# A mixture of experts: the first item's down projection placed ahead of the second item's gate, and the token gather cut in pieces

## The chip, the cores and the metric

The kernel runs on one core of one Trainium2 chip. The metric is the time of one execution on the device, in microseconds (us), as the median of several runs. Engines are named TensorE (PE in the profile; PEld is its weight loading), VectorE (DVE), ScalarE (ACT), GpSimd (POOL) and SyncE (SP), which here issues the transfers of weights.

## What is computed

A backbone of two layers over 256 latent and 256 context tokens of width 1024. Each layer mixes tokens (a state-space half and a convolution half) and then channels; layer 0 has a dense SwiGLU, layer 1 a mixture of 8 experts, of which each token takes two. Everything is float32. The change is in the mixture alone:

```python
logits = h @ w_router + b_router
top_v, top_i = lax.top_k(logits, 2)
gates = sum(one_hot(top_i, 8) * softmax(top_v)[..., None], axis=-2)
for e in range(8):                      # widths 1024 -> 2816 -> 1024
    out += gates[:, e:e+1] * ((silu(h @ w_gate[e]) * (h @ w_up[e])) @ w_down[e])
```

The weights of the eight experts are 277 MB in HBM, and each is read once.

## The kernel before

**Tokens.** The router's result places every token in slots of the experts, which are ranked by how many tokens they have: 640 slots, 128 for rank 0, 96 for ranks 1 to 3, 64 for ranks 4 to 6, 32 for rank 7 (L122). Rank 1 is set beforehand to expert 0, so that its weights can be loaded before the ranking is known. TensorE gathers: for each of 8 chunks k of 128 channels it multiplies the token rows with a selection matrix `Sel`, in two matmuls (two halves of 128 tokens), and ScalarE scales the result from the banks into `xg` (L1109). The first gather takes the 96 slots of rank 1 alone; the rest, 544 columns of each chunk, is `gather_rest` (L1724).

**Items.** The experts' hidden width of 2816 is cut into chunks of 1024, 1024 and 768. An item is one expert's chunk (L1912): gate (8 row tiles in 4 blocks of weights), up (4 blocks) and down (4 or 3 blocks). Items alternate between the experts of a pair of ranks: (1, 4), (0, 6), (2, 5), (3, 7); so item 0 is rank 1, item 1 rank 4, item 2 rank 1, item 3 rank 4. Ranks 1 to 3 have 32-column tiles side by side in the array (a block is some 2.6 us on TensorE), ranks 4 to 6 are light, with 64-column tiles, and rank 0 is heavy, with full tiles. Between gate, up and down: ScalarE applies silu to the gate (`silu_done`), VectorE multiplies with up (`h_ready`), TensorE turns the product (`turn_h`, L1752, one or two parts through one bank, with a copy by ScalarE behind each), and `project_out` (L1822) multiplies with down.

**Order on TensorE.** For each item i: its gate, into which the turns of item i-1 are put behind single blocks; then the down of item i-1; then its up. Item 0 is special: gate, then `gather_rest`, which is all 8 chunks in one piece, then up, then `turn_gates` (L1742): the 16 tiles of the gate values `Sg` turned through four banks. Item 1 starts when ScalarE has copied all of that (`moved`).

**Weights.** SyncE issues one transfer for each block, in the order of use, in one queue (`load`, L629). A table written ahead (L483 to L507) gives each block its place: a ring of 10 places in `arena`, one in `norms`, and one in `Sg` (a part of `work`), which is used by blocks from number `LATE_FROM` = 20 on. A block waits for the block that stood in its place to be used (`block_used`). The first one to take `Sg` waits besides until the gates are turned (L631): `sp.wait_ge(sem("gates_turned"), 4 * ph + 4)`. A wait in this queue holds all loads behind it. Transfers of item 1 wait for `ranked`, as the expert's number is read from memory there.

Of the kernel before, what the change touches and what calls it, by code (L numbers as in the profile page):

```python
# [12 lines left out]
P = 128  # L13
HP = 64
# [9 lines left out]
def hybrid_backbone(nc, x, c, ctx_in, c_ctx, w_ada, b_ada, g_pre_mix, g_post_mix, g_pre_ffn, g_post_ffn, w_in,  # L24
# [27 lines left out]
    with ExitStack() as stack:  # L52
# [74 lines left out]
        FIRST = slice(SLOT0[SET_AT], SLOT0[SET_AT + 1])  # L127
        xg = view(0, [KC, NSLOTS], "k s")
# [264 lines left out]
        ALONE = NI - 1  # L393
        SPREADS = 4 * NH + 4
# [75 lines left out]
        for i in range(NI):  # L470
            sizes += [rows_per_block(i) * (FE if tiny(i) else 1024)] * blocks_in(i)
            gate_end.append(len(sizes))
            if i:
                sizes += [2 * D] * (width(i - 1) // 256)
                down_end.append(len(sizes))
            sizes += [rows_per_block(i) * (FE if tiny(i) else 1024)] * blocks_in(i)
            up_end.append(len(sizes))
            n_parts += parts(i)
            turned.append(n_parts)
# [4 lines left out]
        LATE_FROM = 20  # L484
# [50 lines left out]
        MOVED = 2 * KC + 4  # L535
# [33 lines left out]
        def _(sp):  # L569
# [54 lines left out]
            def experts(ph, by_rank):  # L624
# [4 lines left out]
                def load(n, src, order):  # L629
# [3 lines left out]
                    if ph == 0 and after[m] < 0 and places[m][0] != "Sg":  # L633
                        at_ = places[m][1] if places[m][0] == "arena" else ARENA
                        if at_ < SLOT:
                            sp.wait_ge(sem("glu_done1"), MC)
                        elif at_ < 4 * SLOT:
                            sp.wait_ge(sem("y_done5"), 4 if at_ < 2 * SLOT else KC)
# [22 lines left out]
                for i in range(NI):  # L661
# [71 lines left out]
        def _(act):  # L733
# [373 lines left out]
            def experts(ph):  # L1107
# [6 lines left out]
                for k in range(KC):  # L1114
                    act.wait_ge(sem("gathered"), 2 * KC * ph + 4 * (k // 4) + 4)
# [6 lines left out]
                def copy_rest():  # L1122
                    for k in range(KC):
                        act.wait_ge(sem("gathered"), 2 * KC * ph + KC + k + 1)
                        b = 4 + 2 * (k % 2)
                        tokens_in(k, slice(FIRST.stop, NSLOTS), ps[:, b, 0:NSLOTS - FIRST.stop])
                        tokens_in(k, slice(0, FIRST.start), ps[:, b + 1, 0:FIRST.start]).then_inc(sem("moved"), 1)
                    for i in range(4):
                        act.wait_ge(sem("gates_turned"), 4 * ph + i + 1)
                        act.activation(Gt[:, 4 * (i // 2):4 * (i // 2) + 4, P * (i % 2):P * (i % 2) + P],  # L1130
                                       ps[:, 4 + i, :].rearrange("p (r s) -> p r s", r=4), ACT.Copy).then_inc(sem("moved"), 1)
# [41 lines left out]
                for i in range(NI):  # L1173
                    if i:
                        copy_turned(i - 1)
                    act.wait_ge(sem("block_used"), b0 + gate_end[i])
# [4 lines left out]
                    if i == 0:  # L1181
                        copy_rest()
# [31 lines left out]
        def _(pe):  # L1214
# [490 lines left out]
            def experts(ph):  # L1705
# [18 lines left out]
                def gather_rest():  # L1724

                    pe.wait_ge(sem("selected"), 4 if ph == 0 else 6)
                    for k in range(KC):
                        if k >= 2:
                            pe.wait_ge(sem("moved"), MOVED * ph + KC + k - 1)
                        elif k:  # L1730
                            pe.wait_ge(sem("arow_copied"), 1)
                        else:
                            pe.wait_ge(sem("moved"), MOVED * ph + KC)
                            pe.wait_ge(sem("routed"), 1)
                        b = 4 + 2 * (k % 2)
                        for o, slots in ((ps[:, b, 0:NSLOTS - FIRST.stop], slice(FIRST.stop, NSLOTS)),
                                         (ps[:, b + 1, 0:FIRST.start], slice(0, FIRST.start))):
                            for tt in range(2):
                                last = mm(o, ftok[:, tt, P * k:P * k + P], Sel[:, tt, slots], tt == 0, tt == 1)
                        last.then_inc(sem("gathered"), 1)  # L1740

                def turn_gates():  # L1742

                    pe.wait_ge(sem("moved"), MOVED * ph + 2 * KC)

                    pe.wait_ge(sem("gates_ready"), 2 * (ph + 1))
                    for i in range(4):
                        for j in range(4):
                            last = turn(ps[:, 4 + i, P * j:P * j + P], Sg[:, i % 2, 4 * (i // 2) + j, :])
                        last.then_inc(sem("gates_turned"), 1)  # L1750
# [13 lines left out]
                def project_in(n, i, bank, between):  # L1764
# [26 lines left out]
                    for d in range(KC // 2):  # L1791
                        pe.wait_ge(block_in(n), landed_at(n))
                        if i == 0 and bank == 0:

                            pe.wait_ge(sem("moved"), MOVED * ph + 2 * d + 2)
# [116 lines left out]
                for i in range(NI):  # L1912
# [15 lines left out]
                    if i == 1:  # L1928
                        pe.wait_ge(sem("moved"), MOVED * (ph + 1))
                    n = project_in(n, i, 0, turn_last)  # L1930
                    if i:
# [3 lines left out]
                    if i == 0:  # L1935
                        gather_rest()
# [924 lines left out]
```

## Time and profile before

| | |
|---|---|
| median of 3 runs | 1707.41 us (1706.74 to 1707.84) |
| the profiled execution | 1706.43 us |
| its span, first to last instruction | 1704.7 us |
| TensorE / VectorE / ScalarE busy | 1617.2 / 648.0 / 358.9 us |
| SyncE's transfers | 391.23 MB, 62.9% of 16 DMA engines' span |
| expert stage (first gather to the end) | from 1009 us |

The page's rows on busy time give one digit of busy tenths for each fortieth of the span. TensorE's busy time counts matmuls that are pipelined, so a busy TensorE is not one at its peak. Starts in a timeline are more exact than lengths, since the ends of matmuls are modelled. Rows of one line are kept apart by tile and shape: in the expert stage `arena,work` are weights and gathered tokens, `work,apad` a gather, `ident,work` a turn.

### The profile page before, as it was taken

The page shows a single profiled execution, that of the slowest core. Times are in us where ns is not written, and L with a number is a line of the kernel's source. Part 1 is how long each engine was busy: PE and PEld are TensorE (multiplying, and loading weights), DVE is VectorE, ACT ScalarE, POOL GpSimd, SP SyncE. Part 2 cuts the span into 40 slices and gives each one's busy share as a digit, 9 for nine tenths or more (in the row PEclk, how much of TensorE's full clock was granted, in tenths as well). Part 3 has the DMA queues.
Part 4 walks back from the last instruction along what each step waited for, and adds up shares of the span by engine and source line. Part 5 has one row for each costly group of instructions (what it writes and reads, how often), then busy time and mean ns, then how long its engine had stood idle before and what let it go on. Part 6 is the DMA issues. An engine that isn't in the chain of part 4 may idle for free.

```text
span 1704.7 us, 25772 instructions
## 1 busy us (share of the span) xinstructions
PE 1617.2 (95%) x10896; PEld 926.5 (54%) x10896; DVE 648.0 (38%) x1532; ACT 358.9 (21%) x791; POOL 75.0 (4%) x148
## 2 busy tenths in 40 slices
PE   6999999999999999998997989999999999999985
PEld 2665447778888864444775754334434433343432
DVE  4987973755454511408589362000100010001001
ACT  4334452320111100003656343000100000000001
POOL 2210100000000030000011010000000000000000
PEclk9999999989999999999999989999999999999996
DMA  8513643534433243226144566999999999999997
GB/s 314 162 14 112 239 111 97 148 99 129 119 99 99 57 80 93 68 99 247 50 125 106 142 234 255 414 409 407 412 415 396 390 412 413 409 406 410 403 421 286
DMA packets 181843, 396.35 MB, mean 233 GB/s; under 512 B 34243, under 2 KB 104491, under 8 KB 164570
## 3 DMA queue, kind: packets, MB, share of 16 engines
q1 hardware_dynamic: 176352, 391.23, 62.9%
q0 software_dynamic: 4112, 3.34, 1.2%
q8 instruction: 88, 1.44, 0.3%
q10 hardware_dynamic: 1258, 0.07, 0.0%
q14 instruction: 33, 0.27, 0.0%
HBM read 389.36 MB, written 1.05 MB: 229 GB/s over the span
## 4 chain that ended last, share of the span: by engine, by line
PE 88%; DMA 5%; DVE 3%; ACT 2%; issue 1%; ACTq 0%; DVEq 0%; SPq 0%
PE ps L1216 85%; PE ps L1219 3%; DMA arena<-in_moe_w_up_dram 3%; DMA arena<-in_moe_w_down_dram 2%; DMA arena<-in_w_in_dram 1%; DVE norms L2223 0%; ACT dg L806 0%; DVE arena L2240 0%; ACT work L797 0%; ACT work L798 0%; DVE hT L2245 0%; ACT work L974 0%; DVE arena L2500 0%; ACT hT L757 0%; DVE norms L2289 0%
## 5 line engine op out<-in xcount | busy, mean ns | idle before, releaser
L1216 PE MATMUL ps<-arena,work 128*32 128x256 f32 (+6 forms) x4484 | 587.7, 484 | 17.3 <-DMA arena<-in_moe_w_down_dram 8.2
L1216 PEld LDWEIGHTS ps<-arena,work 128*32 128x32 f32 (+2 forms) x4484 | 262.4, 125 | 320.4 <-issue 247.7
L1216 PE MATMUL ps<-arena 128*128 128x256 f32 (+1 forms) x992 | 288.9, 445 | 6.8 <-DMA arena<-in_w_in_dram 3.9
L1216 PEld LDWEIGHTS ps<-arena 128*128 128x128 f32 x992 | 202.5, 206 | 82.9 <-issue 48.6
L1216 PE MATMUL ps<-work,arena 128*128 128x256 f32 (+2 forms) x784 | 242.4, 467 | 1.3 <-DVE work L2614 1.3
L1216 PE MATMUL ps<-work 128*64 128x64 f32 (+11 forms) x2356 | 229.1, 331 | 12.4 <-DVE work L2579 6.7
L2782 DVE TENSOR_TENSOR work<-work,ps 128x768 f32<-128x768 f32 (+4 forms) x26 | 18.6, 727 | 483.4 <-PE ps L1216 483.4
L1216 PEld LDWEIGHTS ps<-work 128*64 128x64 f32 (+5 forms) x2356 | 158.5, 151 | 76.3 <-issue 60.6
L1216 PEld LDWEIGHTS ps<-work,arena 128*128 128x128 f32 (+1 forms) x784 | 140.7, 190 | 94.1 <-issue 83.1
L1142 ACT ACTIVATE work<-ps 128x512 f32<-128x512 f32 (+3 forms) x35 | 17.7, 506 | 457.2 <-PE ps L1219 457.2
L1216 PE MATMUL ps<-apad,dg 64*64 64x512 f32 (+1 forms) x384 | 67.5, 490 | 9.1 <-ACT dg L806 6.1
L1219 PE MATMUL ps<-ident,work 128*128 128x128 f32 (+4 forms) x360 | 54.0, 287 | 17.5 <-DMA work<-in_conv_b_dram 9.8
L1219 PEld LDWEIGHTS ps<-ident,work 128*128 128x128 f32 (+4 forms) x360 | 42.1, 153 | 47.1 <-issue 30.2
L1216 PE MATMUL ps<-arena,dg 64*64 64x492 f32 (+15 forms) x360 | 61.7, 481 | 0.2 <-ACT dg L806 0.2
L1216 PE MATMUL ps<-norms,work 128*32 128x256 f32 (+5 forms) x392 | 55.2, 502 | 0.0
L806 ACT ACTIVATE dg<-arena,cwT 128x64 f32<-128x64 f32 x186 | 49.1, 339 | 14.5 <-PE ps L1216 14.4
L1088 ACT ACTIVATE norms<-ps 128x256 f32<-128x256 f32 x44 | 16.8, 383 | 162.5 <-PE ps L1216 162.5
L2257 DVE COPY arena<-ps 128x512 f32<-128x512 f32 x8 | 5.5, 692 | 117.5 <-PE ps L1216 100.0
L2572 DVE TENSOR_TENSOR norms<-ps,norms 128x256 f32<-128x256 f32 x44 | 18.7, 425 | 76.4 <-PE ps L1216 76.3
L1216 PE MATMUL ps<-arena,sc 128*32 128x512 f32 x368 | 43.6, 598 | 1.1 <-ACT hT L757 1.1
L1216 PE MATMUL ps<-norms,ones 128*128 128x512 f32 (+1 forms) x68 | 32.8, 591 | 9.9 <-ACT norms L849 4.1
L1216 PEld LDWEIGHTS ps<-apad,dg 64*64 64x64 f32 x384 | 25.0, 132 | 23.1 <-issue 11.8
(395 smaller groups left out, 1192.8 us busy)
## 6 DMA issues: line engine op xcount, KB each, us to landing
arena<-in_moe_w_down_dram SPq DMA_DIRECT2D x65, 1024.0 KB, 14.6
arena<-in_moe_w_up_dram SPq DMA_DIRECT2D x54, 1024.0 KB, 14.3
arena<-in_w_ada_dram SPq DMA_DIRECT2D x23, 2048.0 KB
arena<-in_moe_w_gate_dram SPq DMA_DIRECT2D x45, 1024.0 KB, 13.0
arena<-in_moe_w_up_dram SPq DMA_DIRECT2D x27, 768.0 KB, 14.5
arena<-in_moe_w_gate_dram SPq DMA_DIRECT2D x22, 768.0 KB, 14.8
norms<-in_moe_w_down_dram SPq DMA_DIRECT2D x13, 1024.0 KB, 15.6
arena<-in_w_in_dram SPq DMA_DIRECT2D x6, 2048.0 KB
```

The source lines that it names most:

```text
L806: act.activation(dgs[:, i % 8, :], eye2, ACT.Copy, scale=cwT[:, m, l * CW + ORDER[k]:l * CW + ORDER[k] + 1])\
L1088: act.activation(carried(b, i), product(n), ACT.Copy).then_inc(sem("ffn_t"), 1)
L1142: act.activation(hTs[:, t:t + nt, 0:rows], ps[:, 4, 0:P * nt].rearrange("p (t s) -> p t s", t=nt)[:, :, 0:rows], ACT.Copy).then_inc(sem("h ...
L1216: return pe.matmul(o, lhs, rhs, start=start, stop=stop)
L1219: return pe.transpose(o, i, ident[0:n, 0:n])
L2257: dve.tensor_copy(y(m, cs), ps[:, m % 4, cs]).then_inc(sem(f"y_copied{n}"), 1)
L2572: tt_(out, a, of, ALU.add).then_inc(sem("ffn_c"), 1)
L2782: last = tt_(o, o, ps[rows, 2:4, :].rearrange("p b n -> p (b n)")[:, at_:at_ + n], ALU.mult)
```

## The change

In words: (1) down of item 0 stands behind item 0's up, ahead of item 1's gate, in the queue and on TensorE. (2) The gather of the remaining slots is cut by expert and by slice: `gather_next` takes the 64 slots of rank 4, in banks 4 and 5, behind the second block of item 0's up; the other 480 slots of a chunk (three slices, one bank) are `gather_rest(k)`: chunks 0 and 1 around the turns of item 0, chunks 2 to 5 behind the gate blocks of item 1, chunks 6 and 7 behind its first two up blocks. (3) `turn_gates(i)` is cut in four groups of 4 tiles, which stand behind the four gate blocks of item 3. ScalarE's copies follow that order. (4) `LATE_FROM` is 40 instead of 20.

```diff
+        NEXT = slice(SLOT0[NH], SLOT0[NH + 1])
+        REST = (slice(0, FIRST.start), slice(FIRST.stop, NEXT.start), slice(NEXT.stop, NSLOTS))
...
+        GATES_AT = 3
...
-            if i:
+            if i > 1:
                 sizes += [2 * D] * (width(i - 1) // 256)
...
+            if i == 0:
+                sizes += [2 * D] * (width(i) // 256)
...
-        LATE_FROM = 20
+        LATE_FROM = 40
...
-                    if ph == 0 and after[m] < 0 and places[m][0] != "Sg":
-                        at_ = places[m][1] if places[m][0] == "arena" else ARENA
+                    if ph == 0 and after[m] < 0 and places[m][0] == "norms":
+                        sp.wait_ge(sem("r_tok"), 1)
+                    elif ph == 0 and after[m] < 0 and places[m][0] == "arena":
+                        at_ = places[m][1]
...
-                    if i:
+                    if i > 1:
                         n = load_down(n, i - 1)
                     n = load_in(n, i, moe_up)
+                    if i == 0:
+                        n = load_down(n, i)
...
+                    if i == 1:
+                        for k in range(2, 6):
+                            copy_rest(k)
+                    elif i == GATES_AT:
+                        copy_gates()
                     act.wait_ge(sem("block_used"), b0 + gate_end[i])
...
                     if i == 0:
-                        copy_rest()
+                        copy_next()
+                        copy_turned(i)
+                        for k in range(2):
+                            copy_rest(k)
+                    elif i == 1:
+                        for k in range(6, KC):
+                            copy_rest(k)
...
-                def gather_rest():
+                def gather_next():
 
                     pe.wait_ge(sem("selected"), 4 if ph == 0 else 6)
+                    pe.wait_ge(sem("routed"), 1)
+                    pe.wait_ge(sem("arow_copied"), 1)
                     for k in range(KC):
...
+                        at_ = HP * (k % 4)
+                        for tt in range(2):
+                            last = mm(ps[:, 4 + k // 4, at_:at_ + HP], ftok[:, tt, P * k:P * k + P], Sel[:, tt, NEXT],
+                                      tt == 0, tt == 1)
                         last.then_inc(sem("gathered"), 1)
...
+                def gather_rest(k):
+
+                    if k >= 2:
+                        pe.wait_ge(sem("moved"), MOVED * ph + 2 * KC + k - 1)
+                    for slots, at_ in zip(REST, REST_AT):
+                        for tt in range(2):
+                            last = mm(ps[:, 1 + 2 * (k % 2), at_:at_ + slots.stop - slots.start],
+                                      ftok[:, tt, P * k:P * k + P], Sel[:, tt, slots], tt == 0, tt == 1)
+                    last.then_inc(sem("gathered"), 1)
+
+                def turn_gates(i):
+
+                    if i == 0:
+                        pe.wait_ge(sem("gates_ready"), 2 * (ph + 1))
+                    if i >= 2:
+                        pe.wait_ge(sem("moved"), MOVED * ph + 3 * KC + i - 1)
+                    for j in range(4):
+                        last = turn(ps[:, 1 + 2 * (i % 2), P * j:P * j + P], Sg[:, i % 2, 4 * (i // 2) + j, :])
+                    last.then_inc(sem("gates_turned"), 1)
...
                     def turn_last(d):
-                        if i and d < 2 and d >= 2 - parts(i - 1):
+                        if i > 1 and d < 2 and d >= 2 - parts(i - 1):
                             turn_h(i - 1, d - 2 + parts(i - 1))
+                        if i == 1:
+                            gather_rest(2 + d)
+                        elif i == GATES_AT:
+                            turn_gates(d)
 
                     def spread_last(d):
+                        if i == 0 and d == 1:
+                            gather_next()
+                        elif i == 1 and d < 2:
+                            gather_rest(6 + d)
...
                     if i == 0:
-                        turn_gates()
+                        pe.wait_ge(sem("silu_done"), i0 + 1)
+                        gather_rest(0)
+                        pe.wait_ge(sem("moved"), MOVED * ph + KC + 4)
+                        for j in range(parts(i)):
+                            turn_h(i, j)
+                        gather_rest(1)
+                        n = project_out(n, i)
```

The order on TensorE behind the last two blocks of item 0's up (32x512 and 32x256), before; 64x512 is a light block (item 1's gate), `ident` a turn:

```order
L1216 MATMUL ps<-arena,work 32x512 x8
L1216 MATMUL ps<-arena,work 32x256 x8
L1219 MATMUL ps<-ident,work 128x128 x16
L1216 MATMUL ps<-arena,work 64x512 x4
L1219 MATMUL ps<-ident,work 128x128 x4
L1216 MATMUL ps<-arena,work 64x512 x4
L1219 MATMUL ps<-ident,work 128x128 x2
```

And now, from the second to the fourth block of item 0's up and on to its down, with the gathers named `work,apad`:

```order
L1245 MATMUL ps<-arena,work 32x256 x8
L1245 MATMUL ps<-work,apad 128x64 x16
L1245 MATMUL ps<-arena,work 32x512 x8
L1245 MATMUL ps<-arena,work 32x256 x8
L1245 MATMUL ps<-arena,work 32x512 x8
L1245 MATMUL ps<-arena,work 32x256 x8
L1245 MATMUL ps<-work,apad 128x128 x2
L1245 MATMUL ps<-work,apad 128x192 x2
L1245 MATMUL ps<-work,apad 128x160 x2
L1248 MATMUL ps<-ident,work 128x128 x6
L1245 MATMUL ps<-work,apad 128x128 x2
```

The gates' 16 turns are gone from here, a narrow gather stands inside up, and the first item's six turns stand between two chunks of the rest gather, ahead of down. The gate of item 3 reads now as follows (before, its second and third place held 4 and 2 turns, and the others none):

```order
L1245 MATMUL ps<-norms,work 64x512 x4
L1248 MATMUL ps<-ident,work 128x128 x8
L1245 MATMUL ps<-arena,work 64x512 x4
L1248 MATMUL ps<-ident,work 128x128 x6
L1245 MATMUL ps<-arena,work 64x512 x4
L1248 MATMUL ps<-ident,work 128x128 x4
L1245 MATMUL ps<-arena,work 64x512 x4
L1248 MATMUL ps<-ident,work 128x128 x4
```

Four groups of gate turns have come in, the last of them behind the last gate block. In SyncE's queue, with what each load waits for, the first load into `Sg` (shown as `work`) stood before right behind item 1's up:

```order
L643 DMA arena<-in_moe_w_down_dram 128x2048 [waits block_used] x4
L643 DMA arena<-in_moe_w_up_dram 128x2x1024 [waits block_used] x4
L643 DMA work<-in_moe_w_gate_dram 128x2x1024 [waits block_used,gates_turned]
L643 DMA arena<-in_moe_w_gate_dram 128x2x1024 [waits block_used]
L643 DMA norms<-in_moe_w_gate_dram 128x2x1024 [waits block_used]
```

Now it stands at the first up block of item 3, behind the down of item 2:

```order
L652 DMA arena<-in_moe_w_down_dram 128x2048 [waits block_used] x4
L652 DMA work<-in_moe_w_up_dram 128x2x1024 [waits block_used,gates_turned]
L652 DMA arena<-in_moe_w_up_dram 128x2x1024 [waits block_used] x3
L652 DMA norms<-in_moe_w_gate_dram 128x2x768 [waits block_used]
L652 DMA arena<-in_moe_w_gate_dram 128x2x768 [waits block_used] x3
```

The wait for the gates' turns has moved from block 20 to block 40 of the queue.

## Rows read from the trace of the kernel before

**Rows 1.** The page, part 2: DMA's busy tenths in 40 slices of 42.6 us.
```profile
DMA  8513643534433243226144566999999999999997
```

**Rows 2.** Busy time by stretch: columns in the first line.
```profile
core 0: us, PE busy (x) PEld busy (x) DVE busy (x) ACT busy (x) POOL busy (x), PEclk, DMA share, GB/s
1009.00:1015.80 6.80, 6.67 (x31) 6.70 (x32) 5.81 (x28) 2.52 (x6) 0.00 (x0) 0.50 0.39 123
...
1034.00:1045.00 11.00, 11.00 (x78) 6.21 (x80) 0.00 (x0) 5.23 (x10) 0.00 (x0) 1.00 0.01 1
...
1060.00:1320.00 260.00, 260.00 (x1526) 103.83 (x1523) 12.46 (x18) 15.57 (x28) 0.00 (x0) 1.00 1.02 409
1320.00:1332.00 12.00, 12.00 (x48) 4.83 (x48) 0.00 (x0) 0.81 (x1) 0.00 (x0) 1.00 0.98 341
1332.00:1600.00 268.00, 268.00 (x2405) 104.68 (x2406) 17.24 (x25) 17.84 (x34) 0.00 (x0) 1.00 1.02 410
```

**Rows 3.** TensorE's waits, 1016.5 to 1612; after "..." 1612 to 1694: us, times, longest.
```profile
PE ps L1216 <- issue: 0.9, 1, 0.9
...
PE ps L1216 <- DMA arena<-in_moe_w_down_dram: 8.2, 9, 2.3
```

**Rows 4.** The chain that ended last, 1600 to 1704.7: start, us, what.
```profile
1664.76 26.24 DMA arena<-in_moe_w_down_dram
```

**Rows 5.** SyncE's issues in order of time: start, us, line, transfer, count.
```profile
1057.19 0.42 SPq L643 DMA_DIRECT2D work<-in_moe_w_gate_dram  x1
...
1075.61 5.52 SPq L643 DMA_DIRECT2D arena<-in_moe_w_up_dram  x4
...
1101.79 8.11 SPq L643 DMA_DIRECT2D arena<-in_moe_w_up_dram  x4
...
1117.93 0.37 SPq L643 DMA_DIRECT2D arena<-in_moe_w_gate_dram  x1
...
1130.26 5.52 SPq L643 DMA_DIRECT2D arena<-in_moe_w_up_dram  x4
```

**Rows 6.** Time to landing (last figure, us) of the issues at 1044.28, 1079.05, 1101.79.
```profile
arena<-in_moe_w_down_dram SPq DMA_DIRECT2D x1, 1024.0 KB, 4.7
...
arena<-in_moe_w_up_dram SPq DMA_DIRECT2D x1, 1024.0 KB, 11.9
...
arena<-in_moe_w_up_dram SPq DMA_DIRECT2D x1, 1024.0 KB, 14.4
```

**Rows 7.** Timeline, first gather to second gate: start, us, engine, line, operation.
```profile
1009.13 6.98 PE L1216 MATMUL ps<-work,apad 128*128 128x96 f32 x32 [0.89 <-DVE work L2659]
...
1026.49 15.01 PE L1216 MATMUL ps<-work,apad 128*128 128x416 f32 x64
...
1041.43 10.53 PE L1216 MATMUL ps<-arena,work 128*32 128x512 f32 x128
...
1051.89 1.97 PE L1219 MATMUL ps<-ident,work 128*128 128x128 f32 x16
...
1052.59 2.07 ACT L1130 ACTIVATE work<-ps 128x512 f32<-128x512 f32 x4 [10.00 <-PE ps L1219]
1054.68 1.69 ACT L1134 ACTIVATE work<-work 32x256 f32<-32x256 f32 x4
...
1054.75 1.94 PE L1216 MATMUL ps<-arena,work 128*64 128x512 f32 x8 [0.89 <-issue]
...
1056.62 0.74 PE L1219 MATMUL ps<-ident,work 128*128 128x128 f32 x4
...
1057.29 1.94 PE L1216 MATMUL ps<-arena,work 128*64 128x512 f32 x8
...
1057.40 0.60 ACT L1142 ACTIVATE work<-ps 128x512 f32<-128x512 f32 x1 [1.03 <-PE ps L1219]
...
1059.59 1.94 PE L1216 MATMUL ps<-norms,work 128*64 128x512 f32 x8
```

More of the change, by code:

```diff
@@ L127, in hybrid_backbone @@
         FIRST = slice(SLOT0[SET_AT], SLOT0[SET_AT + 1])
+        NEXT = slice(SLOT0[NH], SLOT0[NH + 1])
+        REST = (slice(0, FIRST.start), slice(FIRST.stop, NEXT.start), slice(NEXT.stop, NSLOTS))
+        REST_AT = (0, FIRST.start, FIRST.start + NEXT.start - FIRST.stop)
         xg = view(0, [KC, NSLOTS], "k s")
@@ L477, in hybrid_backbone @@
             up_end.append(len(sizes))
+            if i == 0:
+                sizes += [2 * D] * (width(i) // 256)
+                down_end.append(len(sizes))
             n_parts += parts(i)
@@ L532, in quarter_of @@
             return v.rearrange("p (k t) -> p k t", t=S)
-        MOVED = 2 * KC + 4
+        MOVED = 3 * KC + 4
         def end_sum(q):
@@ L1120, in experts, with copy_next, copy_rest, copy_gates @@
                     act.activation(arow.rearrange("p (b n) -> p b n", b=2), ps[:, 6:8, :], ACT.Copy).then_inc(sem("arow_copied"), 1)
-                def copy_rest():
+                def copy_next():
                     for k in range(KC):
[L1124 to L1127, printed above, removed]
+                        act.wait_ge(sem("gathered"), 3 * KC * ph + KC + 4 * (k // 4) + 4)
+                        at_ = HP * (k % 4)
+                        tokens_in(k, NEXT, ps[:, 4 + k // 4, at_:at_ + HP]).then_inc(sem("moved"), 1)
+                def copy_rest(k):
+                    act.wait_ge(sem("gathered"), 3 * KC * ph + 2 * KC + k + 1)
+                    for slots, at_ in zip(REST, REST_AT):
+                        last = tokens_in(k, slots, ps[:, 1 + 2 * (k % 2), at_:at_ + slots.stop - slots.start])
+                    last.then_inc(sem("moved"), 1)
+                def copy_gates():
                     for i in range(4):
@@ L1130, in copy_rest @@
                         act.activation(Gt[:, 4 * (i // 2):4 * (i // 2) + 4, P * (i % 2):P * (i % 2) + P],
-                                       ps[:, 4 + i, :].rearrange("p (r s) -> p r s", r=4), ACT.Copy).then_inc(sem("moved"), 1)
+                                       ps[:, 1 + 2 * (i % 2), :].rearrange("p (r s) -> p r s", r=4), ACT.Copy).then_inc(sem("moved"), 1)
                     act.wait_ge(sem("moved"), MOVED * ph + MOVED)
@@ L1722, in experts @@
                     last.then_inc(sem("gathered"), 1)
-                def gather_rest():
+                def gather_next():
                     pe.wait_ge(sem("selected"), 4 if ph == 0 else 6)
+                    pe.wait_ge(sem("routed"), 1)
+                    pe.wait_ge(sem("arow_copied"), 1)
                     for k in range(KC):
[L1728 to L1739, printed above, removed]
-                        last.then_inc(sem("gathered"), 1)
@@ L1742, in turn_gates @@
[L1742 to L1750, printed above, removed]
+                        at_ = HP * (k % 4)
+                        for tt in range(2):
+                            last = mm(ps[:, 4 + k // 4, at_:at_ + HP], ftok[:, tt, P * k:P * k + P], Sel[:, tt, NEXT],
+                                      tt == 0, tt == 1)
@@ L1792, in project_in @@
                         pe.wait_ge(block_in(n), landed_at(n))
-                        if i == 0 and bank == 0:
-                            pe.wait_ge(sem("moved"), MOVED * ph + 2 * d + 2)
+                        if i < 2 and bank == 0:
+                            pe.wait_ge(sem("moved"), MOVED * ph + KC * i + max(2 * d + 2, 4 * i))
                         b = wblock(n)
@@ L1926, in spread_last @@
                             carry(d - 4)
-                    if i == 1:
+                    if i == 2:
+                        pe.wait_ge(sem("moved"), MOVED * ph + 3 * KC - 1)
+                    elif i == GATES_AT + 1:
                         pe.wait_ge(sem("moved"), MOVED * (ph + 1))
                     n = project_in(n, i, 0, turn_last)
-                    if i:
+                    if i > 1:
                         n = project_out(n, i - 1)
```

11 lines of the change are left out of this document (6 added, 5 removed).

## The prediction

> **What bounds the kernel now.** I read the page first: its DMA digits stand at 9 from about 1065 us (slice 25 of 42.6 us) to the last slice but one [rows 1]. TensorE is busy there too, so the question is which of the two sets the end. The windows answer for the queue: it moves 409 to 410 GB/s from 1060 to 1600, with one sag to 341 GB/s between 1320 and 1332, and it is empty from 1034 to 1045 [rows 2]. The waits answer for TensorE: from 1016.5 to 1612 it waited once, 0.9 us, and not for weights; after 1612 it waits for weights [rows 3]. The chain ends accordingly, with 26.24 us of DMA up to 1691.0 and then a tail [rows 4]. So TensorE is never short of weights for 596 us, but the last weights land when the queue has moved them, and the queue runs at its rate from 1060 on: **the end is the moment the queue got going, plus the bytes, plus what the queue loses later**. It loses in one place, the sag, where the buffers are full and it waits for TensorE to free them.
>
> I number the weight blocks (1 MB, 768 KB in each pair's last chunk) from 0 in the order in which SP issues them. Before: 0 to 3 gate and 4 to 7 up of the first item, 8 to 11 gate of the second, 12 to 15 down of the first. Now: down is 8 to 11, the second gate 12 to 15. From 16 on both kernels have one order; 28 to 31 are up of item 2, 32 to 35 gate of item 3, 36 to 39 down of item 2, 40 to 43 up of item 3. Block 15 was issued at 1044.28, when block 4 was used up, and landed 4.7 us later: what one block takes on an idle queue. Block 40 was issued at 1101.79 and landed 14.4 us later, at 1116.2, behind others [rows 5, 6].
>
> **The change, part by part.** *1. The hole at 1034.* Today TensorE gathers from 1026.49 to 1041.43 [rows 7] and uses up no block, so the queue stands still for want of a buffer. Afterwards up follows gate at once, and blocks 4 to 7 are freed from 1029 on. The queue then goes at TensorE's pace until the second item's up blocks. Before, block 30 was issued at 1079.05 and landed 11.9 us later, at 1091.0 [rows 6]. Afterwards it waits for block 19 (11 buffers), used at 1080.8 today (the last of four issues from 1075.61 on) [rows 5] and 1.6 us later by point 2; on a nearly idle queue it lands 4.7 us after that, at 1087.1: a lead of some 4 us.
>
> *2. More work on TensorE.* Removed, from start to start: the gather, 14.94 us (1026.49 to 1041.43); the gates' turns, 2.86 us (1051.89 to 1054.75, 0.89 of it idle); the first item's two turns inside the second's gate. A light block takes 1.72 us (four issues, each released by one, in 5.52 us of which the last 0.37 is the issue itself: 5.15/3) [rows 5]; with four transposes behind it 2.54 (1054.75 to 1057.29), with two 2.30 (to 1059.59) [rows 7]. That is 0.82 and 0.58: 0.12 for a transpose and 0.34 fixed, for breaking into tiled blocks. Sum removed: 14.94 + 2.86 + 1.40 = 19.2 us.
> Added: a gather's column costs 14.94 us / (8 chunks x 2 x 544 columns) = 1.716 ns. The rest gather has 8 x 2 x 480 = 7680 columns, 13.2 us. Six of its chunks go behind single blocks: 6 x 0.34 = 2.0. The other two stand with the first item's six transposes between up and down: 0.34 + 6 x 0.12, and a wait, because the second turn needs the bank that ScalarE copies first: that copy ends 1.38 us after the first turn's start (1056.62 to 1057.40 + 0.60) [rows 7], of which 0.48 are turns, so 1.0 us with hand-over. The narrow gather for the second item (16 matmuls of 64 columns) has no row. By columns it would be 1.8 us. The nearest row is the first gather, 96 columns wide: 6.98 us for 16, 0.43 each, at a granted clock of 0.50 (1.2 GHz), where its columns give 0.33 [rows 2, 7]; so its weight loads paced it, and at full clock 16 x 0.216 = 3.45 us. I take this, plus 0.34. The gates' 16 transposes at item 3 take 1.97 again, with 0.5 for breaking in (two of the four groups ride on turns that stand there already). Two changes of tile shape fewer give back 0.3. Sum added: 13.2 + 2.0 + 2.1 + 3.8 + 2.5 - 0.3 = 23.3 us. **TensorE is 4.1 us later** from item 3 on; 2.4 if the narrow gather's loads hide, 5.5 if each of nine breaks costs 0.5. Without the gates it is 1.6 until item 3.
> The Trainium skill's page "TensorE: Matmul & The Clock Gate" (What happens when you issue a matmul, step by step) says that TensorE pulls weight loads ahead of running matmuls; by that alone the narrow gather would cost its columns, and the whole sum would be 1.7 us smaller. The first gather's 0.43 us speaks against it here.
>
> *3. A wait in SP's queue.* This decides. The spare buffer Sg holds the gates until they are turned, so its first load waits for the fourth group of turns. Today that load is block 20; the turns are over at 1053.9, and it was issued at 1057.19 when its place in the queue came [rows 5, 7]. Afterwards the table gives Sg from block 40 on, and the turns stand behind the four gate blocks of item 3, the last group behind block 35. Block 35 is used at 1117.93 today (the issue that it releases) [rows 5]; afterwards the fourth group ends 4.1 us later, at 1122.0. Block 40 could go when block 28 is used (1101.79 today) but stands until 1122.0, **and every later load is queued behind it on SP**. Block 39 has landed by then (28 used at 1103.4, + 4.7 = 1108.1), so the queue is dry for some 14 us. Block 40 lands at 1122.0 + 4.7 = 1126.7 instead of 1116.2: +10.5 us. TensorE does not feel it at once: it has blocks 36 to 39 in hand, as many as the first up takes 10.53 us for [rows 7], until 1132.
>
> *4. What becomes of the 10.5 us.* From block 40 to the end the queue is at its rate already [rows 2], so it can't catch up, except in the sag: with the queue 10.5 us late and TensorE 4.1, buffers are free there. The sag cost 12 us x (409 - 341)/409 = 2.0 us. Left: 10.5 - 2.0 = **+8.5 us**.
>
> *5. Costed at nothing.* Loads 8 to 10 no longer stand behind the ranking, but block 11 waits for block 0 as before. One buffer less for blocks 20 to 39: they land over 10 us ahead of use. ScalarE's gate copies (2.07 + 1.69 us) [rows 7] now stand ahead of item 3's silu; VectorE needs it only with item 3's up, after four down and four up blocks, 17 us. The rest gather's copies ahead of the second item's silu hide behind its up blocks, 7 us. If that cover went, TensorE would wait under 4 us, and it isn't the bound there.
>
> The sum: the profiled execution took 1706.43 us (span 1704.7); + 8.5 = 1714.9. The median of the runs shown is 0.98 above that execution: **1715.9 us**.
>
> **Rivals.** *A: faster.* The wait passes at once, TensorE's extra work is hidden, and the queue's lead of point 1 reaches the end: 1707.4 - 4 = 1703.4. Its place is block 40; it decides where the gates are turned before block 28 is used. For it speaks that the hole is real. Against it: the order puts the turns behind block 35, and the sag shows TensorE's lateness reaching the queue. The Trainium skill's page "Perfetto Trace Analysis" (Optimization Strategy) says that a kernel with several regimes may gain from interleaving them, which is what is done here with gather and weights; by that rule the time would be this rival's.
> *B: TensorE decides.* The wait costs nothing, but TensorE is 4.1 us later and the sag grows, since there it releases each load: 1711.5, less what the sag absorbs, down to 1709.5.
> *C: it doesn't do what it says*: stall and lead cancel, 1707.4. For that the turns would have to end near 1111.5 (1116.2 - 4.7), 10 us before what the sum gives.
>
> **How the numbers follow.** Forecast 0.86, A 0.05, B 0.06, C 0.03. The forecast's own bounds: the stall from 8.8 (narrow gather by columns) to 11.9 (breaks at 0.5), the recovery from 3 (with the slow start after the sag) to 0 (it comes back elsewhere): +5.8 to +11.9, that is 1713.2 to 1719.3. The range, 1712.5 to 1719.3, adds a little for the run; the rivals lie outside. A measurement tells 0.2% (3.4 us) from no change. Faster 0.05; same, C and half of B, 0.06; slower 0.89.
>
> **What would show it.** Right: SP's issue of item 3's first up block (into work, line 652) standing until 1121 to 1123, released by TensorE, with the DMA at nothing for over 10 us before; no sag at 1320; the last landing near 1699.5. Wrong: that issue follows its neighbour at once, or the fourth group of turns ends before 1112. If TensorE at item 3 is not 3 to 5 us later, point 2 is mis-sized, and the stall with it, one for one.

## The result, and the profile after

The changed kernel takes 1715.16 us in the median of 6 runs (1711.62 to 1716.72), the kernel before 1707.08 (1703.15 to 1708.34): ratio 1.0048, 95% interval 1.0036 to 1.006, so it is slower by 8.1 us, or 0.5%. The forecast was 1715.9. The profiled execution has a span of 1713.6 us (before 1704.7).

Two executions reach the expert stage at slightly different times, before any edit can act. The first gather starts at 1010.66 here and at 1009.13 before [rows 7], so 1.5 us of any later difference come from ahead of the change. Below, "net" means with that start taken off, for every run by its own first gather. Single runs of one kernel lie up to 9.6 us apart, those of the kernel before in two groups (near 1703 us at a mean granted clock of 0.985 and near 1707.5 at 0.981, its trace being of the second and none kept of the first), so sizes are read from the traces and verdicts from the ratios.

The page's DMA digits of the changed kernel (40 slices of 42.8 us, counted from 1) answer to [rows 1]: slices 24 and 25 (985 to 1071 us) have risen from 6 and 6 to 7 and 8, and slice 27 (1114 to 1157 us) has fallen from 9 to 7.

```profile
DMA  8503642535433252226144478979999999999997
```

Busy time by stretch, with the columns of [rows 2]:

```profile
core 0: us, PE busy (x) PEld busy (x) DVE busy (x) ACT busy (x) POOL busy (x), PEclk, DMA share, GB/s
1034.00:1045.00 11.00, 10.63 (x108) 7.05 (x106) 1.87 (x2) 2.92 (x9) 0.00 (x0) 1.00 0.74 274
...
1060.00:1103.00 43.00, 43.00 (x304) 20.36 (x307) 0.69 (x1) 9.32 (x21) 0.00 (x0) 1.00 0.92 336
1103.00:1115.50 12.50, 12.50 (x142) 5.15 (x134) 0.95 (x1) 0.38 (x1) 0.00 (x0) 1.00 0.84 350
1115.50:1123.20 7.70, 7.70 (x43) 3.06 (x46) 0.00 (x0) 2.18 (x5) 0.00 (x0) 1.00 0.00 0
1320.00:1332.00 12.00, 12.00 (x44) 6.75 (x42) 0.69 (x1) 1.05 (x2) 0.00 (x0) 1.00 1.02 401
```

The hole at 1034 is filled (274 GB/s in place of 1), though the stretches beside it have thinned (260 in place of 358 from 1016 to 1034, 266 in place of 322 from 1045 to 1060). The sag at 1320 is gone (401 in place of 341), and there is a new hole of 7.7 us with nothing at all at 1115.5 to 1123.2. SyncE's issues, and its waits from 1095 to 1140 (us, times, longest), tell who made it; they answer to [rows 5]:

```profile
1098.69 6.50 SPq L652 DMA_DIRECT2D arena<-in_moe_w_down_dram  x4
1123.20 0.39 SPq L652 DMA_DIRECT2D work<-in_moe_w_up_dram  x1
1123.70 1.84 SPq L652 DMA_DIRECT2D arena<-in_moe_w_up_dram  x3
```

```profile
SPq L652 <- PE ps L1248: 17.9, 1, 17.9
```

SyncE stood 17.9 us, once, for a transpose of TensorE (L1248), at the load into `work`, that is `Sg`. The three loads behind it go within 2 us: their buffers had long been free. TensorE's timeline, with the narrow gather, the first item's turns, and the gates' turns at item 3 (columns as in [rows 7]):

```profile
1010.66 7.03 PE L1245 MATMUL ps<-work,apad 128*128 128x96 f32 x32 [0.89 <-DVE work L2708]
...
1033.24 3.79 PE L1245 MATMUL ps<-work,apad 128*128 128x64 f32 x32
1036.96 5.37 PE L1245 MATMUL ps<-arena,work 128*32 128x512 f32 x64
...
1044.00 0.63 PE L1248 MATMUL ps<-ident,work 128*128 128x128 f32 x4
1045.40 0.48 PE L1248 MATMUL ps<-ident,work 128*128 128x128 f32 x2 [0.78 <-ACT work L1160]
1045.72 1.81 PE L1245 MATMUL ps<-work,apad 128*128 128x128 f32 x12
...
1114.34 1.18 PE L1248 MATMUL ps<-ident,work 128*128 128x128 f32 x8
...
1117.32 0.94 PE L1248 MATMUL ps<-ident,work 128*128 128x128 f32 x6
...
1120.06 0.65 PE L1248 MATMUL ps<-ident,work 128*128 128x128 f32 x4
...
1122.52 0.66 PE L1248 MATMUL ps<-ident,work 128*128 128x128 f32 x4
1123.10 10.53 PE L1245 MATMUL ps<-arena,work 128*32 128x512 f32 x128
```

The last group ends at 1123.18 and SyncE issues at 1123.20. Down of item 2 starts at 1123.10, where it started at 1117.93 [rows 5]: 5.2 us later, 3.6 net. Time to landing of three issues, at 1083.84 (block 30), 1104.87 (block 39) and 1123.20 (block 40), answering to [rows 6]:

```profile
arena<-in_moe_w_up_dram SPq DMA_DIRECT2D x1, 1024.0 KB, 7.1
...
arena<-in_moe_w_down_dram SPq DMA_DIRECT2D x1, 1024.0 KB, 10.6
...
work<-in_moe_w_up_dram SPq DMA_DIRECT2D x1, 1024.0 KB, 5.6
```

Block 40 lands at 1128.8 where it landed at 1116.2: +12.6, net +11.1. The chain that ended last finishes as in [rows 4], but with the last landing at 1674.82 + 26.22 = 1701.0 (before 1691.0): +10.0, net +8.5. What follows that landing took 12.6 us (before 13.7), so the span grew by 8.9.

```profile
1674.82 26.22 DMA arena<-in_moe_w_down_dram
```

TensorE's waits between 1130 and 1612 (us, times, longest) are new; before there were none for weights [rows 3]:

```profile
PE ps L1245 <- DMA arena<-in_moe_w_down_dram: 1.4, 2, 1.0
PE ps L1245 <- DMA arena<-in_moe_w_up_dram: 1.4, 3, 0.7
PE ps L1245 <- DMA arena<-in_moe_w_gate_dram: 1.1, 1, 1.1
```

### The profile page after: what moved, and what is told of

The parts are those of the page before. It is cut to its first block, busy times and chain, and to the rows that moved or that the text cites. A ratio compares the mean times of both kernels' runs of the same rounds, so it can differ in the third digit from the quotient of the medians.

```text
span 1713.6 us, 25919 instructions
## 1 busy us (share of the span) xinstructions
PE 1623.0 (95%) x10960; PEld 932.9 (54%) x10960; DVE 647.6 (38%) x1532; ACT 363.2 (21%) x807; POOL 75.3 (4%) x148
## 4 chain that ended last, share of the span: by engine, by line
PE 87%; DMA 6%; DVE 3%; ACT 3%; issue 1%; ACTq 0%; SPq 0%; DVEq 0%
PE ps L1245 84%; DMA arena<-in_moe_w_up_dram 4%; PE ps L1248 3%; DMA arena<-in_moe_w_down_dram 2%; DMA arena<-in_moe_w_gate_dram 1%; DVE norms L2272 0%; ACT dg L817 0%; DVE arena L2289 0%; ACT work L808 0%; ACT work L809 0%; DVE hT L2294 0%; ACT work L985 0%; DVE arena L2549 0%; ACT arena L942 0%; DVE norms L2338 0%
## 5 line engine op out<-in xcount | busy, mean ns | idle before, releaser
L1245 PE MATMUL ps<-arena,work 128*32 128x256 f32 (+6 forms) x4528 | 597.0, 485 | 19.5 <-DMA arena<-in_moe_w_down_dram 8.8
L1245 PE MATMUL ps<-work 128*64 128x64 f32 (+12 forms) x2284 | 219.1, 321 | 12.3 <-DVE work L2628 6.7
L1245 PEld LDWEIGHTS ps<-work 128*64 128x64 f32 (+6 forms) x2284 | 155.1, 151 | 72.1 <-issue 57.5
L1248 PE MATMUL ps<-ident,work 128*128 128x128 f32 (+4 forms) x360 | 54.0, 286 | 18.4 <-DMA work<-in_conv_b_dram 9.9
L1248 PEld LDWEIGHTS ps<-ident,work 128*128 128x128 f32 (+4 forms) x360 | 42.0, 153 | 47.8 <-issue 29.9
L1245 PE MATMUL ps<-norms,work 128*32 128x256 f32 (+6 forms) x420 | 53.3, 497 | 0.0
```

The costliest lines, as they stand in the source:

```text
L1245: return pe.matmul(o, lhs, rhs, start=start, stop=stop)
L1248: return pe.transpose(o, i, ident[0:n, 0:n])
```

## The experiments

Three theories stood open, since all of them fit a time of 1715. The stall of SyncE's queue makes the loss; or TensorE's extra work does; or the new order of blocks and the buffer less do. The table has the medians, each beside the kernel before on the same chip, and the last landing of the profiled run, net against that of before.

| kernel | median us | before, same chip | ratio, 95% interval | last landing, net |
|---|---|---|---|---|
| changed | 1715.16 | 1707.08 | 1.0048 (1.0036 to 1.006) | +8.5 |
| no_stall | 1710.47 | 1705.97 | 1.0025 (1.0014 to 1.0037) | +4.0 |
| stall_alone | 1714.51 | 1705.97 | 1.0054 (1.0037 to 1.0071) | +8.0 |
| half_gather | 1704.45 | 1705.97 | 0.9981 (0.9967 to 0.9996) | -2.5 |
| gates_alone | 1709.69 | 1705.97 | 1.0018 (1.0006 to 1.0031) | +4.2 |
| whole_gather | 1707.25 | 1706.17 | 0.9999 (0.9986 to 1.0012) | +0.1 |
| warm_before | 1700.95 | 1706.17 | 0.9971 (0.996 to 0.9983) | -5.2 |
| warm_after | 1704.25 | 1706.17 | 0.9992 (0.9981 to 1.0003) | -1.6 |
| warm_changed | 1710.55 | 1706.36 | 1.003 (1.0017 to 1.0042) | +3.6 |
| warm_whole | 1700.95 | 1706.36 | 0.9977 (0.9965 to 0.9989) | -6.0 |

For the four with extra matmuls, which stand ahead of the first gather, the start is that of the first load of weights (0.1 us early, 0.1 late, 1.5 late and 0.1 early).

**The stall taken away (no_stall).** The changed kernel with

```diff
-        LATE_FROM = 40
+        LATE_FROM = 48
```

> The changed kernel with the spare buffer Sg taken up from block 48 on instead of 40, so that SP never waits for the gates' turns; TensorE's work is unchanged. Theory (the stall is most of the loss): item 3's first up block is issued at the use of block 29, about 1108.9, the queue has no dry stretch at 1115, and what is left is TensorE's 3.7 us of extra work, which the full buffers at 1320 to 1332 pass on to the queue: +3 to +4 us on the kernel before. Rival 1 (the stall is harmless; the split gather or the new order costs the time by itself): +7 us or more. Rival 2 (without the stall the lead from the closed hole reaches the end): 3 to 4 us faster than before.

Measured +4.5 us in the median, a little over the 3 to 4 expected, and +4.0 net at the last landing. SyncE issues block 40 at 1107.13 (expected 1108.9), released by a block's use, and the queue is full where it was empty; the sag is back. An issue row and two windows of this kernel, as above:

```profile
1107.13 5.53 SPq L652 DMA_DIRECT2D arena<-in_moe_w_up_dram  x3
```

```profile
1115.50:1123.20 7.70, 7.70 (x42) 2.96 (x42) 0.00 (x0) 2.27 (x5) 0.00 (x0) 1.00 1.02 408
1320.00:1332.00 12.00, 12.00 (x49) 5.96 (x49) 0.00 (x0) 1.41 (x2) 0.00 (x0) 1.00 0.99 344
```

So the stall is worth 4.5 us in the trace (3.6 in the medians) over what is left without it, and what is left is TensorE's lateness: down of item 2 starts at 1122.78, 3.6 us late net, and the end 4.0. Rival 1 falls (+7 or more), and so does rival 2: there is no lead. Block 40 lands 11.8 us after its issue, at 1118.9, which is 1.5 us net behind before, not ahead of it.

**The stall put into the kernel before (stall_alone).**

```diff
-                        sp.wait_ge(sem("block_used"), ph * n_blocks + after[m] + 1)
+                        sp.wait_ge(sem("block_used"), ph * n_blocks + (36 if m == 40 else after[m]) + 1)
```

> The kernel before with one wait more: SP holds the load of block 40 until block 36 is used (1120.65 in the trace of before, against 1121.6 for the changed kernel, its start 1.6 us later taken off). TensorE's work and every order stay as before. Theory (the stall alone makes the loss): block 40 lands at 1120.7 + 5.6 = 1126.3, +10 us; 2 us of it come back at the sag, which is gone; +8 us at the end. Rival 1 (the queue makes a dry stretch good, or the split costs the time): less than +3 us.

Measured +8.5 us in the median, +8.0 at the last landing (1672.46 + 26.54 = 1699.0). Block 40 lands 5.0 us after its issue, at 1125.7: +9.5 (expected +10). Issue and windows of this kernel:

```profile
1120.69 2.29 SPq L643 DMA_DIRECT2D arena<-in_moe_w_up_dram  x4
```

```profile
1115.50:1123.20 7.70, 7.70 (x80) 2.81 (x80) 0.00 (x0) 0.60 (x1) 0.00 (x0) 1.00 0.16 36
1320.00:1332.00 12.00, 12.00 (x46) 6.29 (x45) 0.00 (x0) 1.41 (x2) 0.00 (x0) 1.00 1.03 401
```

One wait with nothing else changed gives a loss as large as the whole change. The costs of the two experiments (4.0 without the stall, 8.0 with it alone) don't add up to 12, but to 8.5 in the changed kernel. That fits the later of the two counting, since TensorE's lateness and the stall delay the same queue.

**TensorE made earlier (half_gather).** This kernel leaves out half of the rest gather (the first 128 tokens' matmul of each pair):

```diff
-        LATE_FROM = 40
+        LATE_FROM = 48
...
-                        for tt in range(2):
-                            last = mm(ps[:, 1 + 2 * (k % 2), at_:at_ + slots.stop - slots.start],
-                                      ftok[:, tt, P * k:P * k + P], Sel[:, tt, slots], tt == 0, tt == 1)
+                        last = mm(ps[:, 1 + 2 * (k % 2), at_:at_ + slots.stop - slots.start],
+                                  ftok[:, 1, P * k:P * k + P], Sel[:, 1, slots])
```

> As no_stall, with one part of the computation left out: the rest gather runs over the second 128 tokens only, one matmul in place of two for each chunk and slice, which takes 6.6 us of TensorE's work away (half of 13.2); all else stays. Theory (without the stall, TensorE's lateness at the sag decides): TensorE is 2.9 us earlier than before from item 2 on, and the end is 2 to 4 us before that of the kernel before; against no_stall it moves by about the 6.6 us taken away. Rival 1 (the new order costs the time wherever TensorE is): as no_stall, within 2 us.

Measured -1.5 us in the median and -2.5 net at the last landing; against no_stall 6.0 in the median and 6.5 in the trace, for the 6.6 us taken away. The end moves with TensorE one for one, with the new order in place. The order of the blocks costs nothing by itself.

**The gates' turns alone (gates_alone).** In the kernel before, `turn_gates` is cut in four and put behind item 3's gate blocks, as in the changed kernel:

```diff
-        LATE_FROM = 20
+        LATE_FROM = 40
...
+                        if i == 3:
+                            turn_gates(d)
...
-                    if i == 0:
-                        turn_gates()
```

> The kernel before with only the gates' turns moved to item 3's gate blocks and Sg taken up from block 40, as the changed kernel has it; gather, down blocks and order as before. Theory (the stall lasts until the turns end, one for one with TensorE): 2.3 to 2.9 us are taken from TensorE early and 2.1 to 2.5 put back at item 3, so the fourth group ends near 1118, 3.6 us sooner than in the changed kernel; block 40 lands at 1123.5, +7.4; less 2 at the sag, +5 to +6 us. Rival 1 (the split gather and order cost the time, the wait nothing): within 1 us of before.

Measured +3.7 us in the median, +4.2 net at the last landing: less than expected, and far from the rival's nothing. TensorE's last group and SyncE's issue, in this kernel:

```profile
1117.63 0.66 PE L1223 MATMUL ps<-ident,work 128*128 128x128 f32 x4
1118.22 7.08 PE L1220 MATMUL ps<-arena,work 128*32 128x512 f32 x80
```

```profile
1118.32 0.39 SPq L643 DMA_DIRECT2D work<-in_moe_w_up_dram  x1
```

SyncE goes 0.03 us after the last turn (1117.63 + 0.66), and block 40 lands 5.2 us later, at 1123.5: +6.3 net (expected +7.4). TensorE is 0.75 us ahead of before there, not 0.2, and SyncE went 0.7 us sooner than expected. From block 40 on the 2 us that were expected to come back came back (2.1, of which the sag gave the most), so the miss is the stall's size, not its kind: a stall that ends sooner costs less.

**The gather in whole chunks, the order kept (whole_gather).** `gather_next` and the pieces are gone; two whole chunks stand among the first item's turns and six behind its down (the core of the edit):

```diff
-        LATE_FROM = 40
+        LATE_FROM = 48
...
-                        if i == 0 and d == 1:
-                            gather_next()
-                        elif i == 1 and d < 2:
-                            gather_rest(6 + d)
...
-                        for j in range(parts(i)):
-                            turn_h(i, j)
+                        turn_h(i, 0)
                         gather_rest(1)
+                        turn_h(i, 1)
                         n = project_out(n, i)
+                        for k in range(2, KC):
+                            gather_rest(k)
```

> The changed kernel with the gather in one piece again: the order of the blocks (down of the first item ahead of the second gate) stays, Sg is taken from block 48 on as in no_stall, but there is no narrow gather and no chunk behind a single block; two chunks of the whole 544 columns stand between up and down, where they cover the first item's turns, and six behind the down blocks. Theory (the new order costs nothing, the pieces of the gather are what makes TensorE late, and its lateness is what no_stall still loses): TensorE at item 3 is 0.5 us earlier to 0.5 us later than in the kernel before instead of 3.7 later, and the end is within 1.5 us of before. Rival 1 (the order itself, or a buffer less up to block 48, costs the rest): +3 to +5, as no_stall. Rival 2 (the down blocks before the gather give the queue a lead that reaches the end): 3 us faster or more.

Measured: no difference (0.9999; +0.1 net at the last landing). TensorE's rows:

```profile
1052.85 11.32 PE L1232 MATMUL ps<-work,apad 128*128 128x416 f32 x48
...
1118.66 15.83 PE L1232 MATMUL ps<-arena,work 128*32 128x512 f32 x152
```

Down of item 2 starts at 1118.66, 0.3 us late net. So of the changed kernel's 8.5 us none comes from the order, nor from the buffer less, which this kernel has too: the pieces of the gather make TensorE late, and the moved turns make the stall.

**TensorE earlier by its clock (warm_before).** If the end follows TensorE, it should follow it below the time of before, too. The trace of before has the granted clock at 0.50 in the first gather [rows 2, 7]. The kernel before gets extra matmuls in two waits of TensorE ahead of it, both sets at once:

```diff
                     route_row()
+                    for _ in range(12):
+                        mm(ps[:, 5, 384:512], ones[:], ident[:])
                     norm_and_route(n0 + 2)
...
             mm(ps[:, 5, 2 * NE:3 * NE], ones[:], mask[:, 1], False, True).then_inc(sem("counted"), 1)
+            for _ in range(3):
+                mm(ps[:, 4, 384:512], ones[:], ident[:])
```

> The kernel before with 15 extra matmuls whose results nobody reads: 12 of 128 columns where TensorE waits from 986.2 to 989.8, and 3 where it waits from 1008.2 to 1009.1. In both places the granted clock stands at 0.50 behind the wait in the trace of before (989.8 to 995, and 1009.1 to 1015.8, rows of the first gather: 6.98 us). Theory (TensorE's pace up to 1320 sets when the queue gets going and when it is let go at the sag, so TensorE's time is the end's, one for one): if the clock stays at 1.0 the first gather takes 3.5 us instead of 7.0 and the norms before it 2 to 2.5 less, TensorE starts the first gate 5 to 6 us earlier, and the end is 5 to 6 us earlier. Rival 1 (the queue's bytes set the end wherever TensorE stands): within 1.5 us of before. Rival 2 (the extra matmuls don't hold the clock): same as before, the granted clock at 0.50 as now.

Measured -5.2 us (ratio 0.9971; some 2 us against the runs of the kernel before near 1703), -5.2 net at the last landing (1659.68 + 26.02 = 1685.7). Two windows and TensorE's rows, the extra matmuls among them (`ident,ones`; the profile lists each of these float32 matmuls twice, 12 as x24):

```profile
990.00:995.00 5.00, 5.00 (x19) 1.67 (x18) 3.77 (x11) 2.73 (x7) 1.15 (x3) 1.00 1.03 418
1009.10:1015.80 6.70, 6.70 (x79) 3.24 (x81) 5.94 (x24) 4.41 (x9) 0.00 (x0) 1.00 0.81 287
```

```profile
986.03 2.94 PE L1216 MATMUL ps<-ident,ones 128*128 128x128 f32 x24
...
1005.45 0.91 PE L1216 MATMUL ps<-ident,ones 128*128 128x128 f32 x6
1006.48 3.78 PE L1216 MATMUL ps<-work,apad 128*128 128x96 f32 x32
1010.20 1.06 PE L1216 MATMUL ps<-arena,work 128*32 128x512 f32 x8
```

The granted clock stays at 1.00, that is 2.4 GHz instead of 1.2; the first gather takes 3.78 us instead of 6.98, and the first gate starts at 1010.20, 5.8 us sooner than the 1016.03 at which it started before. The end gains 5.2 of them. The Trainium skill's page "TensorE: Matmul & The Clock Gate" (Part 1: The HAM clock gate) says that the lower clock is the default and that activity releases it; the rows agree, 0.50 without the extra matmuls and 1.00 with them.

**The same in the other kernels (warm_after, warm_changed, warm_whole).** The same lines in no_stall, in the changed kernel as it is, and in whole_gather.

> no_stall with the same 15 extra matmuls as warm_before. Theory (end follows TensorE, which is 3.7 us later by the split and 5 to 6 us earlier by the clock): 1 to 3 us faster than before, and 4 us slower than warm_before. Rival (with TensorE no longer late the lead of the closed hole comes through): as fast as warm_before or faster.

> The changed kernel as it is, stall included (Sg from block 40), with the same 15 extra matmuls. Theory (the stall ends when TensorE has turned the gates, so it moves with TensorE one for one): SP issues item 3's first up block 5.8 us sooner, near 1115.9 with the start of the run taken off, block 40 lands near 1121.5 (+5.2 on before instead of +11.0), and the end is 2 to 3.5 us behind that of the kernel before, some 5.5 us ahead of the changed kernel. Rival (the stall has a length of its own, set by the queue or by ScalarE): +6 us or more.

> whole_gather with the same 15 extra matmuls. Theory (TensorE's time decides in either order): TensorE at item 3 is as early as in warm_before within 0.7 us, and the end is 4.5 to 6 us before that of the kernel before, within 1.5 us of warm_before. Rival (once TensorE is early, the down blocks ahead of the gather give the queue a further lead): 8 us or more before the kernel before.

warm_after came out at -1.9 us in the median (its interval reaches 1), 3.3 behind warm_before: TensorE's lateness by the split stays. warm_changed tells most of the stall. TensorE and SyncE there:

```profile
1116.71 0.65 PE L1248 MATMUL ps<-ident,work 128*128 128x128 f32 x4
```

```profile
1117.39 0.39 SPq L652 DMA_DIRECT2D work<-in_moe_w_up_dram  x1
```

```profile
SPq L652 <- PE ps L1248: 17.9, 1, 17.9
```

The issue stands 5.8 us sooner than in the changed kernel (1123.20) and again right behind the last turn; block 40 lands 5.1 us later at 1122.5, +4.8 net (expected +5.2). The time is +4.2 in the median and +3.6 net in the trace, over the 2 to 3.5 expected. The stall's end moves with TensorE, as its start does: SyncE's wait is 17.9 us in both kernels, 5.8 us sooner here. warm_whole is as fast as warm_before in the median (-6.0 against -5.2 at the last landing), far from the rival's 8 us or more, so a lead of the queue does not come through in this order either. **warm_before and warm_whole are both faster than the two kernels**, by 5 us on the kernel before and 13 on the changed one.

## Why the prediction was right, point by point

**The stall (point 3) happened where, how and by whom it was said.** SyncE stood at item 3's first up block until the fourth group of turns was over: 1123.20, net 1121.7, forecast 1122.0. stall_alone shows that this alone makes the loss, no_stall that without it the loss is TensorE's. Block 40 is +11.1 net where the sum had +10.5; landing on the idle queue took 5.6 us instead of 4.7.

**TensorE's extra work (point 2) was sized well.** Net lateness before item 3: 1.5 us (forecast 1.6); at item 2's down, behind the gates' turns: 3.6 (forecast 4.1). The narrow gather took 1036.96 - 1033.24 = 3.72 (forecast 3.8). That it is paced by weight loads was a choice from one row at half the clock; warm_before confirms it, since 96 columns take 3.78 us at full clock and 64 take 3.79; weight loads (PEld) are busy for 3.65 of the 3.72 us of the narrow gather. The Trainium skill's page "TensorE: Matmul & The Clock Gate" (What happens when you issue a matmul, step by step) says that TensorE pulls weight loads ahead of running matmuls; here matmuls of 64 columns don't hide them. The first item's turns took 1045.72 - 1044.00 = 1.72 (forecast 2.1, with 1.0 of waiting for ScalarE; it was 0.78).

**The recovery (point 4) was right in sum, with an entry missing.** From +11.1 at block 40 to +8.5 at the end 2.6 us came back (forecast 2.0). The sag gave 1.6 and small pieces 0.6. Another 1.2 came near block 71, where one landing took 3.7 us behind its predecessor in the trace of before and 2.6 here; the queue was full there in both, and what makes such a long landing stays open. On the way there 0.8 was lost. TensorE was not 4.1 us late at the sag but 7.2, since it ran out of weights: it waited 2.8 us for them between 1140 and 1200, and 3.9 in all. The forecast said that it holds out until 1132 and nothing of what follows. It cost little, because the queue was later still. That the sum came out at +8.5 to the tenth is luck: a stall that cost 0.6 us more and a recovery 0.6 us larger cancel.

**Point 1 was wrong in the landing, and it did not matter.** Of the lead of 4 us at block 30, net 1.5 was there. The block was issued at 1083.84, net 1082.3, which is the forecast's 1080.8 + 1.6, but took 7.1 us to land, not 4.7: the queue was not nearly idle, since block 29, issued 1.7 us sooner, was in it until 1087.1. Down of item 2 (block 39) was to have landed at 1108.1; it landed 10.6 us after 1104.87, at 1115.4. So the queue was dry for 7.7 us, not 14, and the sign of "over 10 us" failed. The failing step is "on a nearly idle queue it lands 4.7 us after that". Net of the start, the lead was still 8 us at block 24; it went from there to block 32, in a stretch where the queue slowed. One line each for the kernel before, gates_alone, no_stall and half_gather, to set beside the changed kernel's 336 GB/s above:

```profile
1060.00:1103.00 43.00, 43.00 (x388) 15.45 (x388) 0.69 (x1) 2.09 (x4) 0.00 (x0) 1.00 1.02 414
1060.00:1103.00 43.00, 43.00 (x404) 15.63 (x404) 0.69 (x1) 2.00 (x3) 0.00 (x0) 1.00 1.01 409
1060.00:1103.00 43.00, 43.00 (x302) 20.08 (x304) 0.69 (x1) 9.30 (x21) 0.00 (x0) 1.00 0.93 333
1060.00:1103.00 43.00, 43.00 (x338) 17.05 (x338) 0.69 (x1) 8.87 (x21) 0.00 (x0) 1.00 1.01 388
```

What slowed it is the gather itself, which had been taken out of the hole and put between item 1's blocks. With the buffers full, each load there waits for a block's use, and TensorE used one block in 3.7 us, a chunk and the block behind it:

```profile
1059.78 1.91 PE L1245 MATMUL ps<-work,apad 128*128 128x128 f32 x12
1061.62 1.94 PE L1245 MATMUL ps<-arena,work 128*64 128x512 f32 x8
```

SyncE's loads followed at that pace (1063.60, 1067.44, 1071.15, 1074.85, 1078.42). half_gather shows it: it differs from no_stall by the halved chunks alone, moves 388 GB/s where no_stall moves 333, and has block 39 landed 6.0 us early net where no_stall has it 1.5 late. The buffer less (point 5, costed at nothing) is not the reason by itself: both of these have 11 buffers there, as the changed kernel has, and so has gates_alone, with the gather in one piece and 409 GB/s. What one buffer more would give the new order was not tried. The sum survived because block 40 lands by the wait's end, wherever block 39 stands.

**The rivals.** A (the lead carries) falls by no_stall, where no lead is left at block 40. Nor does a lead carry where there is one: in half_gather and warm_after block 40 lands 6.0 and 5.6 us early net, but TensorE is only 2.4 and 2.1 early at item 2's down (1116.82 and 1115.92), and the last landing comes 2.5 and 1.6 early. B (TensorE decides) has about the right price for a kernel without the stall: +2.1 to +4.1 was said, and no_stall is +4.0 in the trace and +4.5 in the median. C (stall and lead cancel) had no lead to cancel with. The Trainium skill's page "Perfetto Trace Analysis" (Optimization Strategy) says that a kernel with several regimes may gain from interleaving them. Here the interleaving did fill the hole at 1034 and gained nothing, with the stall or without: no_stall is slower than before, whole_gather level with it.

## What to carry to other kernels

A wait in an in-order queue of loads is paid by every load behind it. When a step is moved later, look for what in that queue waits for it, and let the first such wait come only where it passes at once (here a table's 48 for 40 gave back some 4 us). Where buffers are full at a later point, the pace of the engine that frees them sets the time there, so closing a hole in the transfers earlier gains nothing if that engine is made later in the bargain: cost the pieces before cutting a step up (here 3.7 us for a gather of 64 columns, whose share of the large one was 1.8 by columns). Where loads wait for each block's use, work put between the blocks slows the loads as well, so a hole closed that way can come back as a slower stretch (336 GB/s in place of 414). And look at such an engine's clock behind its waits.

## What the runs showed of the hardware that was not expected

Fifteen matmuls of 128 columns, whose results nobody reads, put into waits of 3.5 and 0.9 us, kept the granted clock at 1.00 where it had been 0.50, and took 5.8 us off TensorE's way to the first gate. In the trace of before, a wait of 0.9 us behind 1.3 us of 8-column matmuls was followed by 6.8 us at half the clock [rows 2, 7]:

```profile
1006.95 0.61 PE L1216 MATMUL ps<-mask,before 128*128 128x8 f32 x4
1007.42 0.82 PE L1216 MATMUL ps<-mask,ones 128*128 128x8 f32 x6
```

A gather of 96 columns (3.78 us) and one of 64 (3.79 us) take the same time at full clock: 0.24 us for each of 16 matmuls with its own 128 x 128 weights.

Behind a dry stretch of the queue, a block of 1 MB took 5.6, 5.0, 5.2 and 5.1 us to land in the four runs with a stall (changed, stall_alone, gates_alone, warm_changed), against 4.7 in [rows 6]; what makes the difference was not tried.
